# Gated DeltaNet heads of an eight-core encoder: the merging stage regrouped, with twelve projection products placed in it

## The edit

The output norm (`output_rms`, `finish`, `turn_outputs`, `gate_outputs`) of head h moves from the merging of head h+1 to the end of head h. The keys' products need only the keys by channel and no longer wait for the transposed keys; the sums of squares of the keys come from one ScalarE square and eight TensorE products with a column of ones, in place of eight squares with an accumulator. The key transposes and their copies move to steps 1 and 3 of the recurrence. The five taps of the values' convolution move to steps 0 and 1 of the recurrence, and 12 of the 120 fill products stand in the merging. The banks are dealt out anew, and two weight splits change their place. The diff, cut to its core:

```diff
+EARLY_MMS = 12
+KEYS_AT = (1, 3)
...
+        def key_sums(h):
+            return psum[1 if h else 5][:, 0:NC]
+        def kk_bank(h, half):
+            return psum[2 + half if h else 6 + half]
+        def turned_bank(h, half):
+            return psum[2 if h else half]
...
             def turn_keys(h, half):
-                pe.wait_ge(silu_done, h * 3 + 1)
-                pe.wait_ge(proj_evicted[half], B0 + 3 * (h + 1) + EV_FREE)
-                if half == 0 and h > 1:
-                    pe.wait_ge(gated, h - 1 + HEAD_FREE)
+                if h == 0:
...
+                elif half == 0:
+                    pe.wait_ge(low_done, h * 2 + 2)
+                else:
+                    pe.wait_ge(nat_out, h * 2 + 1)
...
             def key_products(h, half):
-                pe.wait_ge(nat_out, h * 2 + (half + 1))
+                pe.wait_ge(silu_done, h * 3 + 1)
+                if h:
+                    pe.wait_ge(carry_out, h * UNIT_GROUPS)
...
+            def sum_key_squares(h):
+                pe.wait_ge(k_squared, h + 1)
+                if h:
+                    pe.wait_ge(proj_evicted[1], B0 + 3 * (h + 1) + EV_FREE)
+                for c in range(NC):
+                    mm = pe.matmul(key_sums(h)[:, c:c + 1], k_sq[:, c * P:(c + 1) * P], ones[:, 0:1],
+                                   start=True, stop=True)
+                mm.then_inc(k_summed, 1)
...
             # TensorE, head(h): carry(1)
                     if h and g == 1:
-                        pe.wait_ge(osq_step, (h - 1) * O_STEPS + 1)
+                        pe.wait_ge(gated, h + HEAD_FREE)
...
-                    if h and g == 1:
-                        turn_outputs(h - 1)
+                if more > 1:
+                    project_head(h + 2, 0, EARLY_MMS // 2)
+                for g in range(2):
+                    second_rows(g)
+                if more > 1:
+                    project_head(h + 2, EARLY_MMS // 2, EARLY_MMS // 2)
                 if more:
-                    turn_keys(h + 1, 0)
-                second_rows(0)
-                if more:
-                    turn_keys(h + 1, 1)
-                second_rows(1)
+                    for half in range(2):
+                        key_products(h + 1, half)
                 for g in range(UNIT_GROUPS):
                     last_rows(g)
+                    if more and g == 0:
+                        sum_key_squares(h + 1)
                     if g + 2 < UNIT_GROUPS:
                         second_rows(g + 2)
-                    if more and g == 1:
-                        for half in range(2):
-                            key_products(h + 1, half)
...
-                        a, b = (FILL_MMS * m // FILL_SLOTS for m in (slot, slot + 1))
+                        a, b = (EARLY_MMS + (FILL_MMS - EARLY_MMS) * m // FILL_SLOTS for m in (slot, slot + 1))
...
                             pe.wait_ge(vn_out[d], h * IN_CH + (i if d == FWD else i - OUT_CH) + 1)
+                            if more and i == 0:
+                                pe.wait_ge(low_done, h * 2 + 4)
...
+                    if more and i in KEYS_AT:
+                        turn_keys(h + 1, KEYS_AT.index(i))
                     fill(i, 2)
                 if more:
                     end_of_front(h + 1, more > 1)
-                else:
-                    turn_outputs(h)
+                turn_outputs(h)
...
             # VectorE, head(h)
                 for g in range(UNIT_GROUPS):
                     add_rows(g, first_made, 4, first_out)
-                    if g == 0:
-                        if h:
-                            finish(h - 1)
-                        if h and more:
-                            convolve(h + 1, 1)
-                    if g == 1 and h:
-                        gate_outputs(h - 1)
+                    if g == 0 and h and more:
+                        split(B0 + 4 * (h + 2), 0)
+                if h and more:
+                    convolve(h + 1, 1)
+                    split(B0 + 4 * (h + 2) + 1, 1)
                 for g in range(2):
                     add_rows(g, second_made, 6, second_out)
-                if h and more:
-                    split(B0 + 4 * (h + 2) + 1, 1)
                 if more:
-                    convolve(h + 1, 2, 0, 2)
+                    token_factors(h + 1)
...
-                    if more and g == 0:
-                        convolve(h + 1, 2, 2, 2)
-                    elif more and g == 1:
-                        token_factors(h + 1)
...
-                    if i == 0 and part:
-                        convolve(h + 1, 2, 4, 1)
+                    if (i, part) == (0, 1):
+                        convolve(h + 1, 2, 0, 3)
+                    if (i, part) == (1, 0):
+                        convolve(h + 1, 2, 3, 2)
...
+                finish(h)
                 if more > 1:
-                    convolve(h + 2, 0)
-                    split(B0 + 4 * (h + 3), 0)
-                if not more:
-                    finish(h)
-                    gate_outputs(h)
+                    convolve(h + 2, 0, 0, 2)
+                gate_outputs(h)
+                if more > 1:
+                    convolve(h + 2, 0, 2, 3)
...
             # ScalarE
             def take_keys(h, half):
...
-                for c in range(4):
-                    n = 4 * half + c
-                    mv = act.activation(o_dir[:, half, c, :], psum[half][:, c * P:(c + 1) * P], ACT.Square,
-                                        accum_out=tokens(h)[:, NORM, n:n + 1])
-                mv.then_inc(nat_out, 1)
+            def square_keys(h):
+                act.wait_ge(silu_done, h * 3 + 1)
...
+                act.activation(k_sq, keys_t(h), ACT.Square).then_inc(k_squared, 1)
...
                 token_roots(h)
+                if h:
+                    output_rms(h - 1)
...
                     take_group(g, carry_made, 2, xm, carry_out)
-                    if g == 1 and h:
-                        output_rms(h - 1)
-                    if g == 1 and more:
-                        silu(h + 1, 0)
                 if more:
+                    split(B0 + 4 * (h + 2) + 1, 1)
                     take_raw(3, 1, h + 1)
-                    take_keys(h + 1, 0)
+                    silu(h + 1, 0)
+                    square_keys(h + 1)
                     silu(h + 1, 1)
                     square_q(h + 1)
-                if more:
-                    take_keys(h + 1, 1)
                     decays(h + 1, 0, NU if h == 0 else IN_UNITS)
...
+                    if more and i in KEYS_AT:
+                        take_keys(h + 1, KEYS_AT.index(i))
```

More of the change, by code:

```diff
@@ L320, in program @@
         o_own = rhs
+        k_sq = o_dir.rearrange("p d c t -> p (d c t)")
         used[0] = inv_t0
@@ L438, in program @@
         kk_done = sem("kk_done")
+        k_squared = sem("k_squared")
+        k_summed = sem("k_summed")
         bk_done = sem("bk_done")
@@ L803, in turn_keys @@
             def turn_keys(h, half):
-                pe.wait_ge(silu_done, h * 3 + 1)
-                pe.wait_ge(proj_evicted[half], B0 + 3 * (h + 1) + EV_FREE)
-                if half == 0 and h > 1:
-                    pe.wait_ge(gated, h - 1 + HEAD_FREE)
+                if h == 0:
+                    pe.wait_ge(silu_done, 1)
+                    pe.wait_ge(proj_evicted[half], B0 + 3 + EV_FREE)
+                elif half == 0:
+                    pe.wait_ge(low_done, h * 2 + 2)
+                else:
+                    pe.wait_ge(nat_out, h * 2 + 1)
                 for c in range(4):
                     t = (4 * half + c) * P
-                    mm = pe.transpose(psum[half][:, c * P:(c + 1) * P], keys_t(h)[:, t:t + P], ident[:, :])
+                    mm = pe.transpose(turned_bank(h, half)[:, c * P:(c + 1) * P], keys_t(h)[:, t:t + P], ident[:, :])
                 mm.then_inc(nat_turned, 1)
@@ L815, in key_products @@
                 kT = kT2[:, h % 2, :, :]
-                pe.wait_ge(nat_out, h * 2 + (half + 1))
+                pe.wait_ge(silu_done, h * 3 + 1)
+                if h:
+                    pe.wait_ge(carry_out, h * UNIT_GROUPS)
                 for c in range(4 * half, 4 * half + 4):
-                    mm = pe.matmul(psum[half if h else 6 + half][:, (c % 4) * P:(c % 4 + 1) * P], kT[:, c, :], kT[:, c, :],
+                    mm = pe.matmul(kk_bank(h, half)[:, (c % 4) * P:(c % 4 + 1) * P], kT[:, c, :], kT[:, c, :],
                                    start=True, stop=True)
                 mm.then_inc(kk_done, 1)
+            def sum_key_squares(h):
[6 more added lines that the diff above has]
+                mm.then_inc(k_summed, 1)
             def rest_of_front(h, fill):
@@ L835, in rest_of_front @@
                 pe.wait_ge(q_out, h * 2 + 2)
+                pe.wait_ge(nat_out, h * 2 + 2)
                 for c in range(IN_CH):
@@ L853, in turn_outputs @@
             def turn_outputs(h):
-                pe.wait_ge(proj_evicted[0], B0 + 3 * (min(h + 2, DH - 1) + 1) + EV_FREE)
```

(34 more changed lines are left out.)

## The program it belongs to

```python
proj = h @ w_in
qkv = jax.nn.silu(centred_conv(proj[..., :3 * DN_WIDTH], conv_w))     # 5 taps
z = proj[..., 3 * DN_WIDTH:4 * DN_WIDTH]
k = l2_normalize(qkv[..., DN_WIDTH:2 * DN_WIDTH])                      # x * rsqrt(sum(x * x) + eps)
A = jnp.where(strict, jnp.einsum('bhncd,bhnsd->bhncs', kb, kc) * decay, 0.0)
sol = lax.linalg.triangular_solve(A, rhs, left_side=True, lower=True, unit_diagonal=True)
def step(state, xs):                                                   # over the chunks
    v_new = u_i - jnp.einsum('bhcd,bhde->bhce', w_i, state)
    out = jnp.einsum('bhcd,bhde->bhce', qd_i, state) + jnp.einsum('bhcs,bhse->bhce', qk_i, v_new)
    state = state * jnp.exp(gl_i)[..., None, None] + jnp.einsum('bhcd,bhce->bhde', kd_i, v_new)
    return state, out
o = o_fwd + o_bwd
o = o * lax.rsqrt(jnp.mean(o * o, axis=-1, keepdims=True) + EPS) * out_norm_w
o = o * jax.nn.silu(z)
return o @ w_out
```

## Where the time went without the edit

| what | value |
|---|---|
| time, median of 3 runs | 1469.4 us (1466.6 to 1472.02) |
| the profiled execution's own time | 1470.76 us |
| its span (slowest core, core 5) | 1468.5 us |
| spans of the eight cores | 1456.2 to 1468.5 us |
| mean granted TensorE clock | 0.932 (core 5), 0.932 to 0.941 over the cores |
| TensorE busy / VectorE busy / ScalarE busy / GpSimd busy | 87% / 57% / 41% / 17% |

### Its profile

How to read it: one execution, slowest core, us unless ns; L and a number is a source line. 1 busy time by engine, 2 the same in 40 slices (tenths; PEclk the granted TensorE clock), 3 DMA queues, 4 the chain that set the end, 5 groups by cost and what they waited for, 6 DMA issues and landing times. The chain is left out here.

```text
span 1468.5 us, 19174 instructions; the slowest of 8 cores (1456.2 to 1468.5 us)
## 1 busy us (share of the span) xinstructions
PE 1277.5 (87%) x7127; PEld 1093.0 (74%) x7127; DVE 839.8 (57%) x1724; ACT 604.7 (41%) x1445; POOL 251.6 (17%) x156
## 2 busy tenths in 40 slices
PE   3999999999999999993978778888888889897866
PEld 1778888888888888883856667777777778786755
DVE  5432256225522553236577687768696868687723
ACT  4344333433334334342243453535454536354422
POOL 1311112111211121103243221011111010101103
PEclk9999999999999999996979889989898989898778
DMA  7502210122102201213222231212121212121002
GB/s 204 89 30 58 59 44 29 46 57 58 44 29 64 69 29 29 59 45 114 65 72 49 58 76 33 54 33 69 33 69 33 69 33 57 45 54 41 11 29 86
DMA packets 75139, 81.77 MB, mean 56 GB/s; under 512 B 30848, under 2 KB 59656, under 8 KB 74792
## 3 DMA queue, kind: packets, MB, share of 16 engines
q1 hardware_dynamic: 75048, 80.55, 20.8%
HBM read 70.31 MB, written 10.22 MB: 55 GB/s over the span
## 5 line engine op out<-in xcount | busy, mean ns | idle before, releaser
L554 PE MATMUL bank<-h_hi,w_hi 128*128 128x512 f32 x672 | 275.6, 410 | 5.5 <-POOL w_lo L2095 5.5
L554 PE MATMUL bank<-h_hi,w_lo 128*128 128x512 f32 x672 | 265.4, 395 | 0.0
L554 PE MATMUL bank<-h_lo,w_hi 128*128 128x512 f32 x672 | 264.2, 393 | 0.0
L2095 POOL TENSOR_TENSOR w_lo<-w_raw,w_hi 128x1024 fp32r<-128x1024 f32 (+1 forms) x64 | 149.7, 2342 | 617.4 <-ACT w_hi L1730 617.4
L1167 DVE SCALAR_TENSOR_TENSOR arena<-bank,arena 128x384 f32<-128x384 f32 (+2 forms) x96 | 51.7, 538 | 250.7 <-PE bank L625 250.5
L554 PEld LDWEIGHTS bank<-h_hi,w_hi 128*128 128x128 f32 x672 | 128.0, 190 | 29.4 <-issue 6.2
L554 PEld LDWEIGHTS bank<-h_hi,w_lo 128*128 128x128 f32 x672 | 127.3, 189 | 28.0
L554 PEld LDWEIGHTS bank<-h_lo,w_hi 128*128 128x128 f32 x672 | 128.0, 190 | 23.0
L1730 ACT ACTIVATE w_hi<-w_raw 128x1024 fp32r<-128x1024 f32 (+1 forms) x88 | 90.0, 1025 | 71.8 <-PE bank L554 43.4
L1767 ACT ACTIVATE arena<-bank 128x512 f32<-128x512 f32 (+1 forms) x96 | 50.4, 524 | 147.8 <-PE bank L637 147.4
L582 PE MATMUL bank<-h_hi,w_hi 128*128 128x512 f32 x240 | 102.8, 428 | 6.2 <-ACT arena L1863 3.8
(11 more groups left out here) (240 smaller groups left out, 2472.3 us busy)
## 6 DMA issues: line engine op xcount, KB each, us to landing
w_raw<-d_wA SPq DMA_DIRECT2D x40, 512.0 KB, 3.9
w_raw<-d_wB SPq DMA_DIRECT2D x40, 512.0 KB, 3.8
arena<-d_xT SPq DMA_DIRECT2D x16, 512.0 KB, 8.0
arena<-gate_rows SPq DMA_DIRECT2D x24, 256.0 KB, 4.5
arena<-xch SPq DMA_DIRECT2D x8, 528.0 KB, 4.2
xch<-arena SPq DMA_DIRECT2D x4, 528.0 KB, 5.9
xch<-arena SPq DMA_DIRECT2D x8, 264.0 KB, 4.6
arena<-bias_copies SPq DMA_DIRECT2D x16, 128.0 KB, 7.5
```

Of the source, the lines that this page charges most:

```text
L554: mm = pe.matmul(ps_proj[n][:, :], wt, ht, start=(r == 0), stop=(r == per - 1))
L2095: pool.tensor_tensor(w_lo[:, b, 0:n], w_raw[:, b, 0:n], w_hi[:, b, 0:n].bitcast(F32), ALU.subtract).then_inc(w_lo_done, 1)
```

## Forecast, written ahead of the run

The prediction took products on TensorE to bound the recurrence and waits on VectorE to hold up the merging. Nearly 6 us for six heads, perhaps 3 for the seventh, made some 38 us; discounted by a fifth, 1440 us, range 1423 to 1462.

## On the chip

Run time went down by 1.2%.

The changed kernel took 1452.28 us (median of 4 runs) against 1470.71 us before (median of 4): a ratio of 0.9876, 95% interval 0.9849 to 0.9904. All ratios here leave out the executions in a slower state, in which one die's cores show a lower granted clock, as in one of these four (1480.78 us). The time fell, as forecast, by 18 us; the forecast was 29. Its profiled execution took 1450.84 us, with a span of 1448.5 us on core 5, again the slowest; the spans of the cores lie between 1438.8 and 1448.5 us, and core 5's mean granted clock is 0.948 (0.932 before).

What follows compares the result with a forecast made beforehand.

Steps and rivals of the forecast that it cites:

- The merging, forecast 4.6 us shorter a head: Merging of each head: first two waits gone, about 2 us off the third, about 0.5 us held back; 4.6 us saved.
- the waits for the scaled and for the gated outputs: Merging: TensorE's waits on VectorE, 1.02 us and 2.04 us ahead of the key transposes, both taken off, 3.1 us.
- 2 us to the taps: Merging: taps in VectorE's queue ahead of and between the merge additions; moving them takes about 2 us off the 3.50 us wait.
- the early split and the sums of key squares: Merging's path: these two hold back about 0.5 us of the saving per head.
- The twelve products, forecast 2.8 us off the recurrence: Recurrence: twelve fill products, 0.23 us apart at full clock, leave it, 2.8 us.
- a recurrence 1.3 us shorter, all told: Recurrence: fill products leaving (2.8 us) against key transposes entering (about 1 us); 1.3 us of the difference counted.
- the keys' move into it: Recurrence: eight key transposes enter it, costing about 1 us.
- The discount for the inverses' transfer: A fifth off the 38 us: the substitution's end governs the inverses, so a recurrence shortened on TensorE alone would wait there.
- The feared delay by VectorE's taps: Recurrence: five taps (6 us) delay substitution and inverses; 2 us lost on six heads, 1481 us; slower by over 0.5%: 0.09.
- The stages as I read them: Each head about 71 us: recurrence 45.9 us, TensorE busy 43.57 us, bound by products; merging 25.1 us, TensorE busy 17.67 us.
- six heads with fill at nearly 6 us and the seventh at 3: Second layer's eight heads: nearly 6 us saved on each of six, perhaps 3 us on the seventh, little on the last.
- the forecast's 38 us before its discount: Whole kernel: savings of all heads together, some 38 us, before a fifth was taken off.

## Afterwards

### Why the forecast came out on the right side, and its steps

**The main cause.** The kernel became 1.2% faster (ratio 0.9876, 0.9849 to 0.9904) chiefly because four convolution taps, each over 128x1024 elements, left VectorE's queue in the merging, where VectorE stands on the path (the fifth stood in step 0 of the recurrence before the change too). They held VectorE for 4.63 us: 2.60 us between the final additions, and ahead of these, in the kernel before, 0.75 and 1.28 us:

```profile
1032.02 0.75 DVE L1388 TENSOR_SCALAR arena<-arena,conv_w 128x1024 f32<-128x1024 f32 x1
1032.81 1.28 DVE L1392 SCALAR_TENSOR_TENSOR arena<-arena,conv_w 128x1024 f32<-128x1024 f32 x1
```

With these taps alone moved in the kernel before, and nothing regrouped, TensorE's wait ahead of the first recurrence product fell from 3.50 to 0.78 us, the kernel's ratio was 0.9903 (0.9843 to 0.9963), and a head (mean of heads 1 to 5 and of all eight cores, in profiled executions) fell from 75.0 to 72.3 us; the whole change takes it to 72.0 us. The two kernels' intervals overlap, so which of them is faster is not decided by the times. With four taps put back into the changed kernel's merging the ratio rose from 0.9876 to 0.9962, by 0.9%.

**What the other two parts did.** The regrouping (output norm, gating, keys' products and sums), with taps and fill products left where they had been, gained nothing: 1.0013 (1.0000 to 1.0027), a head of 75.6 us. With the taps moved as well but no products in the merging the ratio was 0.9947 (0.9924 to 0.9970) and a head 73.9 us, 1.7 us more than with the taps alone; the twelve products in the merging then took it to 72.0 us. So the regrouping cost about what the products gave. The products were not run in the merging without the regrouping.

**The merging, forecast 4.6 us shorter a head, was 4.4 us shorter on core 5 and 3.9 us over all cores; its parts do not stand by themselves.** I gave 3.1 us to the waits for the scaled and for the gated outputs, 2 us to the taps, and 0.5 us back for the early split and the sums of key squares. Over all cores the regrouping alone took 2.8 us from the merging (3.6 on core 5), the taps alone, with both waits still there at 1.02 and 2.04 us, took 3.4 us (4.4 on core 5), and both together 4.2 us (4.3 on core 5; no products in the merging). Taken in the order of my sum, the regrouping first, the parts are 2.8 us and then 1.4 us (1.9 us with the products in place), near my 2.6 and 2 us. Taken the other way round they are 3.4 us and then 0.8 us: each part alone takes most of it, since both clear one stretch bound by VectorE's queue. And what the regrouping takes here it does not keep, as its recurrence shows below. What the key sums cost was not isolated: they put 16 one-column products into TensorE's queue (eight in the source), 1.84 us of a merging in which it is now busy 19.31 of 20.77 us, and VectorE waits 3.42 us for them, as TensorE's and then VectorE's timeline of the changed kernel show:

```profile
1022.09 1.84 PE L850 MATMUL bank<-ones,arena 128*128 128x1 f32 x16
```

```profile
1023.97 0.17 DVE L1451 TENSOR_SCALAR arena<-bank 128x8 f32<-128x8 f32 x1 [3.42 <-PE bank L850]
```

**The twelve products, forecast 2.8 us off the recurrence, took 2.1 us off it.** With all 120 back in the recurrence of the changed kernel it was 44.6 us for 42.5, the merging 20.9 us for 20.8, and the kernel's ratio was 0.9947 for 0.9876. This step holds; its size was a third too large.

**The step that failed: a recurrence 1.3 us shorter, all told. It became 0.7 us longer (41.8 to 42.5 us on core 5; 41.5 to 42.3 us over all cores).** I counted the keys' move into it as 1 us of TensorE's time alone. The regrouping without taps and products lengthened the recurrence by 3.0 us. Of these, 1.7 to 1.9 us are not TensorE's work but ScalarE's order. At step 3 ScalarE waited 1.44 us for the second half of the key transposes, copied them in 0.60 us, and only then loaded the SiLU's table (1.28 us), ran the SiLU (1.06 us) and split a weight tile (1.05 us), all ahead of the read that step 4 needs. With the SiLU put ahead of the copy, and no work changed, the recurrence fell from 42.5 to 40.6 us and the ratio from 0.9876 to 0.9821 (0.9783 to 0.9858); in the regrouping alone the same turn took it from 44.8 to 43.1 us. The rest, 1.1 to 1.3 us, is of the size of the eight transposes, and TensorE's busy time in the recurrence rose by 0.7 us with the regrouping alone (40.6 to 41.3); that it is theirs was not tested. A second wait stands in the changed recurrence that the forecast had at nothing: 1.50 us at step 0 for VectorE's decay products of the keys, which fall behind the merging's end now that this comes sooner. With the taps alone moved there were 1.19 us at that place, in the kernel before no wait of that size. What the table load takes is as the Trainium skill gives it, "ScalarE: Activation LUTs", section "What ACT_TABLE_LOAD costs", about 1283 ns: the trace agrees with 1.28 us.

**The discount for the inverses' transfer had no ground.** I took a fifth off because a recurrence shortened on TensorE alone would wait for the inverses, whose substitution VectorE ends behind it. The runs show that the substitution follows: with the twelve products out of the recurrence, and nothing else changed, it was 2.1 us shorter (44.6 to 42.5 us) and the substitution ended 2.0 us sooner behind its start (46.35 to 44.35 us; core 5, means of heads 1 to 5). With the SiLU first, 1.9 us shorter, it ended 1.9 us sooner (42.42 us). VectorE's queue is tied to the steps of the recurrence. From the substitution's end to the first inverse transpose it was 6.75 us before and 7.27 us in the changed kernel, so at most 0.5 us a head went there. That the discount brought the forecast nearer is luck: what was missing lay in the recurrence. The feared delay by VectorE's taps did not come in heads 1 to 5: with the taps alone moved their recurrence was 0.2 us longer. It came in the seventh head, without fill products: 37.3 us for 33.7 with the taps alone moved, and 35.0 us for the changed kernel's 37.4 with four taps put back.

**The stages as I read them.** I took the recurrence for 45.9 us and a head for 71 us. The window behind that figure, 969.00 to 1014.90 us, begins 4.4 us behind the recurrence's first product and takes in the front. The recurrence of that head up to the front, and TensorE's busy time in it, were in the kernel before:

```profile
964.58:1006.70 42.12, 40.64 (x219) 34.26 (x220) 29.77 (x90) 15.09 (x37) 4.07 (x6) 0.92 0.12 29
```

That products bound it stands (40.64 of 42.12 us); a head was 75.4 us, not 71. No term of the sum was worked out from the wrong figures.

**First and seventh head.** I counted six heads with fill at nearly 6 us and the seventh at 3. The first gave 0.1 us on core 5 and lost 1.6 us over all cores: it has no output of an earlier head to wait for, and its merging stayed at 22.2 us on core 5 while TensorE's busy time in it rose from 18.0 to 20.8 us. The seventh has no fill products to cover a late engine: its merging fell by 4.1 us, its recurrence rose by 3.7 us, since the taps held step 1 back by 2.7 us (5.4 to 8.1 us behind the start) and the copy held step 4. Together, on core 5: 3.7 us ahead of the first head, 0.1 in it, 15.4 in heads 1 to 5, and 0.3 lost in the seventh, 18.8 us up to the start of the last head. Over all cores: 3.2 us ahead of the first head, 1.6 lost in it, 14.8 in heads 1 to 5 and 1.4 in the seventh. Against the forecast's 38 us before its discount, heads 1 to 5 gave 15 us and not 29.5, the first nothing and not 5.9, the seventh at most 1.4 and not 3. The 3.2 us ahead of the first head are for the most part scatter: there the changed kernel reached 860.1 us on average, five kernels whose instructions are the same up to that point reached it after 860.4 to 863.4 us, the kernel before and the one with its taps alone moved after 863.3 and 863.0 us.

### What to carry to other kernels

Waits in a stage that another engine's queue bounds do not add up as savings: sum the work that the bounding engine has in the stage, and take out what the stage does not need; here four taps alone were worth nearly as much as the whole change. When work is moved to a stage, cost it on every engine that touches it and at the place in each queue where it lands: a copy that waits for a late producer must stand behind the work that is ready. Test a change of many parts by its smallest part first.

### What the runs showed of the hardware

A product with one column took TensorE nearly as long as one with 128: 16 one-column products ran in 1.84 us and 16 key products of 128 columns in 1.95 us in the same merging, about 0.115 and 0.12 us each. Each stands behind its own load of the stationary operand, 0.19 us long for the one-column products. The Trainium skill, "TensorE: Matmul & The Clock Gate", section "LDWEIGHTS (loading the stationary operand)", has the load's time depend on the stationary operand's columns, P/1.2 ns, which is 107 ns for 128: the spacing here, 115 ns, lies near it, while the load's own record is longer, 192 ns.

The granted clock in the merging (core 5, heads 1 to 5) was 0.87 to 0.93 before the change and 1.00 with it; with the 12 products taken out it was 0.85 to 1.00, with the regrouping alone 0.92 to 1.00, with the taps alone 0.92, and 1.00 in one head. It hardly set the recurrence: in the changed kernel a recurrence at 1.00 took 41.90 us and one at 0.92 took 42.64 us, the waits being 1.7 us longer in the former.

VectorE's first tap, a multiplication of 128x1024 by a scalar, took 0.75 us in the front but 1.68 us at step 0, where a GpSimd memset ran from 1031.30 to 1032.69 us. VectorE's and GpSimd's timelines there, changed kernel:

```profile
1005.43 0.75 DVE L1426 TENSOR_SCALAR arena<-arena,conv_w 128x1024 f32<-128x1024 f32 x1
...
1031.55 1.68 DVE L1426 TENSOR_SCALAR arena<-arena,conv_w 128x1024 f32<-128x1024 f32 x1
```

```profile
1031.30 1.39 POOL L2158 MEMSET arena<- 128x1536 f32 x1 [15.67 <-DVE arena L1483]
```

The Trainium skill, "SBUF — State Buffer", section "Who interferes with whom", says that this kind of operation in a two-port mode and a GpSimd operation hold the same port pair and that the later one is blocked. The trace agrees roughly: the tap ended 0.54 us behind the memset's end (1033.23 and 1032.69), where one that began only then would have ended 0.75 us behind it. It was so in all seven heads with that tap, each 0.25 us behind a memset's start and 1.68 us long. No run moved the memset, so that it is the cause is not shown by itself.
